# The order of ScalarE's copies within a step of the input projection

## The diff under test

In ScalarE's step of the projection the two blocks for the page tile (`keep_keys` and `regroup`) move from behind the token-major eviction to ahead of it. No instruction, operand, wait or semaphore is added or taken away; only their order in ScalarE's stream changes, and only in the steps that have both jobs (16 to 26).

```diff
                     if i == 4:
                         ...
                         A.copy(grow[0:ND, 2], bank(6, 48, 24, 0, ND)).then_inc(g_row.sem, 1)
+                    if Z_TILE <= i < Z_TILE + 16:
+                        keep_keys(i - Z_TILE, 3)
+                    if Z_TILE - 1 <= i < Z_TILE + 16:
+                        regroup(i - Z_TILE + 1)
                     if c in TM_COL:
                         col = TM_COL[c]
                         act.wait_ge(tm_t.sem, tm_t.after(l, k + 1))
                         A.copy(tm[:, 0:2, col:col + 128], bank(2, 0, 256).rearrange("p (t f) -> p t f", t=2))
                         A.copy(tm[0:ND, 2, col:col + 128], bank(2, 256, 128, 0, ND)).then_inc(tm_ev.sem, 1)
                         k += 1
-                    if Z_TILE <= i < Z_TILE + 16:
-                        keep_keys(i - Z_TILE, 3)
-                    if Z_TILE - 1 <= i < Z_TILE + 16:
-                        regroup(i - Z_TILE + 1)
                     if c == 8:
```

## The computation

```python
z = jnp.einsum('btd,dn->btn', x, w_in) + b_in        # n = 5656, the last 2048 of it merge gates
parts = jnp.split(z, SPLIT_POINTS, axis=-1)          # q_nsa, kv_nsa, kv_win, g_nsa, q_dil, kv_dil, g_merge
...
full = jnp.concatenate([past_nsa, kv_nsa], axis=1)   # the samples' paged cache of 1024 rows
...
hid = jax.nn.gelu(chunks[:, :-1] @ w1h[:, 0] + chunks[:, 1:] @ w1h[:, 1] + pe_term)   # compressed keys, values
```

## Where the time went without the edit

| | |
|---|---|
| median of the runs | 1597.98 us (the lowest 1597.64) |
| the profiled execution's own time | 1600.79 us |
| its span, first to last instruction | 1599.1 us |
| what lies around the span | 1.7 us |
| mean granted TensorE clock | 0.967 of full speed |
| busy: TensorE / VectorE / ScalarE / GpSimd | 91% / 21% / 18% / 10% of the span |

### One profiled run, no edit

One profiled execution on the slowest core, in us unless ns is written; L12 is line 12 of the kernel. 1 busy time (PEld: TensorE's weight loads), 2 busy tenths in 40 slices (PEclk: granted clock), 3 DMA queues, 4 the chain that ended last, 5 costly groups with the idle time before them and its releaser, 6 DMA issues.

```text
span 1599.1 us, 22144 instructions
## 1 busy us (share of the span) xinstructions
PE 1450.4 (91%) x8234; PEld 1107.3 (69%) x8234; DVE 338.4 (21%) x833; ACT 292.9 (18%) x760; POOL 156.5 (10%) x256
## 2 busy tenths in 40 slices
PE   6998877989999899999989989588999989999996
PEld 5676565767767677777757667466777667777774
DVE  1022113144432211100021210413444221110002
ACT  0111214124320211100021121322433011110002
POOL 2011132400000000000201104150000010000000
PEclk9899997989999999999999999799999999999998
DMA  9855336576565455556745643457666545655561
GB/s 222 248 182 161 102 95 159 146 253 223 186 202 210 158 184 189 197 178 241 243 144 164 175 113 117 108 157 220 221 210 213 205 150 183 210 183 184 184 233 58
DMA packets 212547, 288.18 MB, mean 180 GB/s; under 512 B 14069, under 2 KB 201671, under 8 KB 211143
## 3 DMA queue, kind: packets, MB, share of 16 engines
q1 hardware_dynamic: 194870, 190.47, 39.2%
q10 hardware_dynamic: 7538, 71.31, 11.8%
q0 software_dynamic: 10048, 25.19, 5.9%
HBM read 277.03 MB, written 72.49 MB: 219 GB/s over the span
## 4 chain that ended last, share of the span: by engine, by line
PE 85%; DVE 4%; ACT 4%; DMA 3%; issue 2%; SPq 1%; POOLq 0%; DVEq 0%; POOL 0%; ACTq 0%
PE psum L1493 77%; PE psum L1497 8%; DMA pages<-in_cache_nsa_kv 2%; DMA block_no<-const_block_no 1%; ACT regrouped L880 1%; DVE arena L1466 0%; DVE pt L1369 0%; ACT kt L890 0%; ACT arena L903 0%; ACT xT L1099 0%; DVE logit L1264 0%; SPq L469 0%; ACT logit L1003 0%; DVE logit L1427 0%; DVE arena L1469 0%
## 5 line engine op out<-in xcount | busy, mean ns | idle before, releaser
L1493 PE MATMUL psum<-arena,w_ring 128*128 128x288 f32 (+2 forms) x2816 | 679.4, 404 | 12.2 <-ACT arena L1099 9.3
L1493 PEld LDWEIGHTS psum<-arena,w_ring 128*128 128x128 f32 x2816 | 536.3, 191 | 156.6 <-issue 17.3
L1493 PE MATMUL psum<-xT,w_ring 128*128 128x288 f32 x1408 | 363.0, 411 | 0.0
L1493 PEld LDWEIGHTS psum<-xT,w_ring 128*128 128x128 f32 x1408 | 261.8, 191 | 76.2 <-issue 10.4
L1092 ACT ACTIVATE arena<-arena 128x576 f32<-128x576 f32 x16 | 10.7, 683 | 369.7 <-DVE arena L1464 369.7
L1475 DVE TENSOR_TENSOR arena<-arena 128x288 f32 x64 | 29.3, 458 | 224.0 <-ACT arena L1109 224.0
L758 POOL DMA_DIRECT2D pages<-in_cache_nsa_kv x64 | 38.3, 598 | 292.4 <-issue 159.6
L1109 ACT ACTIVATE arena<-psum 128x288 f32<-128x288 f32 x64 | 26.3, 410 | 221.3 <-PE psum L1493 221.3
L1493 PE MATMUL psum<-arena 64*128 64x128 f32 (+6 forms) x310 | 54.9, 375 | 12.2 <-DMA arena<-const_oh_pcmp 9.9
L1179 DVE COPY arena<-psum 128x512 f32<-128x512 f32 x66 | 45.5, 692 | 86.9 <-PE psum L1497 85.4
L1497 PE MATMUL psum<-ident,pages 128*128 128x128 f32 x156 | 33.9, 302 | 32.8 <-ACT kt L890 17.8
(11 more groups left out here) (232 smaller groups left out, 1132.2 us busy)
## 6 DMA issues: line engine op xcount, KB each, us to landing
w_ring<-in_w_ff SPq DMA_DIRECT2D x64, 1024.0 KB, 5.5
w_ring<-in_w_in SPq DMA_DIRECT2D x44, 1024.0 KB, 5.7
out<-in_cache_dil_w ACTq DMA_DIRECT2D x8, 1984.0 KB
pages<-in_cache_nsa_kv POOLq DMA_DIRECT2D x64, 192.0 KB, 4.2
pages<-in_cache_nsa_kv SPq DMA_DIRECT2D x64, 192.0 KB, 4.4
w_ring<-in_w_o SPq DMA_DIRECT2D x8, 1024.0 KB, 7.4
out<-in_cache_nsa_win ACTq DMA_DIRECT2D x8, 992.0 KB
arena<-in_cache_dil_w SPq DMA_DIRECT2D x46, 128.0 KB, 4.9
```

The source lines that it names most:

```text
L1493: return T.matmul(out, w, x, start=start, stop=stop, **kw)
```

## Measured

New time over old: 0.9834, so faster.

The changed kernel takes 1570.72 us (median of 4 runs, 1570.34 to 1575.17) against 1597.98 us for the one before: 27.3 us less by the medians. One of the four runs of the kernel before took 1784.54 us, far from every other run of it, and is left out here and in the ratio. The ratio, taken from the means, is 0.9834 with an interval from 0.9811 to 0.9857, which is 26.6 us less. That is faster, and by less than 2%. The profiled execution took 1570.63 us, and its span is 1569.0 us against 1599.1 before.

The account below looks back on a forecast made before the run. TensorE bounds the kernel, stalled in the projection by ScalarE's key copy and regrouping queued behind the eviction. Saving 14.49 us in each of two layers, 29.0, from the 1597.98 us median gives 1569.0 us; range 1565 to 1576.

Parts of the forecast that it names:

- The length of a step: Projection steps with both jobs: 4.87 us each instead of 6.32, so 14.49 us less a layer.
- Handovers that are already satisfied: Tile's transposes, two a step: taken as costing nothing; at 0.14 us each, 5.6 us less would be saved.
- What is late next: Projection steps after the change: ScalarE has at least 1.9 us spare, VectorE's copy of the regrouped tile 3.4 us.
- One sign: ScalarE in the projection: each key copy runs right behind its transposes, the regrouping ahead of the eviction, as in step 13.
- Loads: Page loads on GpSimd and SyncE: issued off TensorE as before, 1.76 us after the key transposes; demand rises to 164 GB/s.
- the 8 us: Regrouping's wait for a page: landed after 6.6 us at the longest, wanted after 14.6, so 8 us spare, cost 0.
- Behind the loops: Stretches after each projection: change taken as 0, with a spread because the fall of the clock there may move.
- the spread of 4.4 us: Clock falls behind the projections: at most 4.4 us of the 8.8 us between layers is time lost.
- The shortage of banks: Rival, key transposes: their one bank must be copied out whatever the order, so time stays at 1598; chance 0.02.
- The slower rival: ScalarE's queue: a late page holds up eviction and TensorE's transposes; 1634 us at a 30 us landing; chance 0.01.
- More than 2%: Rival, behind both projections: clock falls also shorten, needing 3.0 us beyond the sum; 4.4 would give 1564.6; chance 0.12.
- half lost: Rival, projection steps: the new pace makes some tiles late by pages or a queue; 1583.5 us; chance 0.06.

Follow-up runs that it names:

- the kernels with one stop: Two kernels, each against the one before: only the key copy ahead of the eviction, 1596.56 us; only the regrouping ahead, 1593.59 us.
- the regrouping-only kernel: Against the kernel before: only the regrouping moves ahead of the eviction, the key copy stays behind it; 1593.59 us, ratio 0.9953.
- The kernel with two steps less of lead: Against the changed kernel: loads of tiles 4 to 15 held back by two steps; 1574.60 us, ratio to the kernel before 0.9833.
- the two-bank kernel: Against the kernel before, same order: keys of odd tiles are transposed into a second bank; 1599.32 us, ratio 0.9997.
- with late pages: Both orders, loads of tiles 4 to 15 held until the matmuls of the step using them are done: 1759.96 us new order, 1757.33 us old.

## Review

### Why the prediction was right

The forecast was 1569.0 us, the median is 1570.7; the saving was put at 29.0 us, the loops give 29.1 and the medians 27.3.

*The length of a step* without the stall was put together from steps that have one job each: 3.88 + 0.33 + 0.66 = 4.87, measured 4.87. The ten steps were forecast at 50.24 us a layer and take 50.18. Taking the difference of whole steps, and not the 10.5 us a layer that the table of waits shows, was what made the sum right: the rest, 4.0 us a layer, is the seam that each stop leaves between the transposes. Two stops a step cost some 0.4 us beyond their waits, and the kernels with one stop show 0.2 (6.06 - 4.87 less the wait of 1.0, and 5.97 - 4.87 less 0.9). The prediction put this rest down to the two key transposes, which run apart from the next four; but in the regrouping-only kernel all six run together, and still the stop costs 0.2. The sum doesn't hang on this reason.

*Handovers that are already satisfied* were bounded at 0.14 us each and taken as nothing: they are nothing (nine transposes in 0.98 us).

*What is late next*: ScalarE's spare time was put at 1.9 us at least; its rows show 3.56 us of idling ahead of the eviction in a step without scores and 3.43 in one with them, which lasts longer by the scores. One sign was put too sharply: the key copy does not run right behind its transposes as in step 13, but 0.25 us after them (127.83 + 0.38 to 128.46), since the eviction of the chunk before stands between. With so much spare this costs nothing. VectorE's copy has its bank free in time, as counted.

*Loads*: GpSimd issues a page 1.77 us after the key transposes start (127.83 to 129.60), where it was 1.76 before, and SyncE 1.27 (to 129.10), where it was 1.26. The profile names the regrouping as what released GpSimd, as it did in step 13; but in step 19, where ScalarE waits for page scores first and regroups only at 139.35, GpSimd issues at 139.33, again 1.77 us after the key transposes start at 137.56. So the loads go out off TensorE, as predicted, and the demand rose to 163 GB/s (forecast 164) without a wait of TensorE. The kernel with two steps less of lead bears out that the 8 us were spare for TensorE.

*Behind the loops* little was given back: the tails are equal, and what differs elsewhere is 1.0 us with both signs. But the fall of the clock did move. The stage behind the first tail (200.18 to 284.49 before, 183.96 to 266.26 after) is 2.0 us shorter at a granted clock of 0.85 against 0.86; the one behind the second (969.75 to 1053.17 and 938.20 to 1023.08) is 1.5 us longer at 0.84 against 0.90. Both lie within the spread of 4.4 us, and that they nearly cancel, so that the forecast's 0 came out, is luck.

*The rivals.* The shortage of banks is refuted by the change, which keeps the one bank and closes the gap, and by the two-bank kernel (64.73 us, as before). The Trainium skill ("Perfetto Trace Analysis", section "Optimization Strategy") says that a gap which repeats can mean too little buffer space; here the gap repeated ten times a layer, and space alone did nothing. The slower rival, a late page at the head of ScalarE's queue, has the mechanism right (5.0 us of eviction held back) and the consequence wrong: TensorE needs the page sooner than the eviction, so the page sets the pace in either order. The Trainium skill's statement that ScalarE's queue is strictly first in, first out ("TensorE: Matmul & The Clock Gate", section "Architectural detail: the array is 16× 32×32, not 1× 128×128") agrees with the trace there: an eviction whose transposes were out at 170.65 started at 175.65, behind the copy that waited for the page. More than 2% and half lost did not come about.

### What to carry to other kernels

Where a step of a pipeline ends in several copies on one in-order engine, ask of each not how long it takes but in which step its input is ready and in which its output is asked for; a copy whose input is a step old belongs ahead of one whose input comes a step late. Work out what such a reordering is worth from whole steps that lack the stall, since moving one of two waited-for copies only brings the other to the front: 5.3 and 7.0 us here, 29.1 for both.

### What was not expected

Two things about stops of TensorE. The short ones here cost more than their wait: after a stop of 0.9 us six transposes took 0.87 us in place of 0.66, at clock 1.00. With long ones the granted clock was lower: with late pages TensorE stood still for 4.5 to 7.3 us a step, and the busy-time view of both kernels (columns as above; first the new order, then the old) shows a granted clock of 0.77, so that about half of the time was at 1.2 GHz:

```profile
124.00:260.00 136.00, 84.73 (x292) 58.62 (x291) 13.31 (x22) 13.49 (x39) 5.91 (x10) 0.77 0.25 68
```

```profile
124.00:260.00 136.00, 83.49 (x296) 57.85 (x294) 13.31 (x22) 14.82 (x42) 6.48 (x11) 0.77 0.25 68
```

The last four transposes of a step, timed on their own, take 1.09 us there in place of 0.63, the 16 matmul records of a step 4.6 to 6.1 us in place of 3.88, which is about the 2 us by which the steps came out longer than expected. The 1.05 us of stops a step in the kernel before had left the clock at 1.00.
